# Giving the low parts of the weights of four weight flows to GpSimd

**Trace summary.** One profiled execution on the slowest core, in us unless ns is written; L12 is line 12 of the kernel. 1 busy time (PEld: TensorE's weight loads), 2 busy tenths in 40 slices (PEclk: granted clock), 3 DMA queues, 4 the chain that ended last, 5 costly groups with the idle time before them and its releaser, 6 DMA issues. The chain is left out here.

```text
span 4378.0 us, 46946 instructions
## 1 busy us (share of the span) xinstructions
PE 3967.9 (91%) x18490; PEld 3231.8 (74%) x18490; DVE 2112.8 (48%) x3248; ACT 1442.6 (33%) x2243; POOL 301.8 (7%) x192
## 2 busy tenths in 40 slices
PE   9997779998899868987889998999998997888998
PEld 7885667887788757776767776777887886666787
DVE  3334563444533445554354555665446564233563
ACT  2222444443322332222333333333332322444332
POOL 0000000000000000002445550000000000000000
PEclk9998989999999989998999999999999999898999
DMA  4332102222233210001112223223332332110332
GB/s 146 97 94 60 34 34 92 79 85 87 82 97 97 81 62 27 26 15 49 61 58 77 81 73 97 89 87 97 95 105 62 96 97 71 54 42 20 106 97 87
DMA packets 94319, 328.05 MB, mean 75 GB/s; under 512 B 10416, under 2 KB 11440, under 8 KB 93744
## 3 DMA queue, kind: packets, MB, share of 16 engines
q1 hardware_dynamic: 94128, 325.40, 23.8%
HBM read 319.06 MB, written 6.29 MB: 74 GB/s over the span
## 5 line engine op out<-in xcount | busy, mean ns | idle before, releaser
L1135 DVE TENSOR_TENSOR s_w_lo<-s_w_raw,s_w_hi 128x1024 fp32r<-128x1024 f32 (+2 forms) x394 | 471.6, 1197 | 651.8 <-ACT s_w_hi L1128 649.1
L1155 PE MATMUL s_acc<-xn_hi,s_w_hi 128*128 128x512 f32 x1744 | 688.5, 395 | 52.1 <-DVE s_w_lo L1135 24.1
L1155 PE MATMUL s_acc<-xn_lo,s_w_hi 128*128 128x512 f32 x1744 | 682.7, 391 | 0.0
L1155 PE MATMUL s_acc<-xn_hi,s_w_lo 128*128 128x512 f32 x1744 | 682.1, 391 | 0.0
L1128 ACT ACTIVATE s_w_hi<-s_w_raw 128x1024 fp32r<-128x1024 f32 (+2 forms) x394 | 405.5, 1029 | 550.2 <-PE s_acc L1155 433.7
L1155 PEld LDWEIGHTS s_acc<-xn_hi,s_w_hi 128*128 128x128 f32 x1744 | 329.6, 189 | 135.6 <-DVE s_w_lo L1135 32.6
L1155 PEld LDWEIGHTS s_acc<-xn_lo,s_w_hi 128*128 128x128 f32 x1744 | 329.9, 189 | 68.8 <-issue 1.2
L1155 PEld LDWEIGHTS s_acc<-xn_hi,s_w_lo 128*128 128x128 f32 x1744 | 329.6, 189 | 68.9
L1155 PE MATMUL s_acc<-hidden_hi,s_w_hi 128*128 128x512 f32 x784 | 305.2, 389 | 1.0 <-DVE s_w_lo L1135 1.0
L1155 PE MATMUL s_acc<-hidden_hi,s_w_lo 128*128 128x512 f32 x784 | 305.1, 389 | 0.0
L1155 PE MATMUL s_acc<-hidden_lo,s_w_hi 128*128 128x512 f32 x784 | 305.1, 389 | 0.0
(11 more groups left out here) (679 smaller groups left out, 7698.6 us busy)
## 6 DMA issues: line engine op xcount, KB each, us to landing
s_w_raw<-in_f_up SPq DMA_DIRECT2D x132, 512.0 KB, 3.8
s_w_raw<-in_g_up SPq DMA_DIRECT2D x64, 512.0 KB, 3.7
s_w_raw<-in_f_down SPq DMA_DIRECT2D x48, 512.0 KB, 3.5
hg_w_raw<-in_hg_w SPq DMA_DIRECT2D x32, 512.0 KB, 4.0
s_w_raw<-in_g_down SPq DMA_DIRECT2D x32, 512.0 KB, 3.7
fox_w_raw<-in_fox_w SPq DMA_DIRECT2D x27, 512.0 KB, 3.6
hg_w_raw<-in_mg_w SPq DMA_DIRECT2D x24, 512.0 KB, 3.8
br_w_raw<-in_mg_w SPq DMA_DIRECT2D x22, 512.0 KB, 3.5
```

The costliest lines, as they stand in the source:

```text
L1135: dve.tensor_tensor(self.lo[:, s % self.SLOTS, 0:cols], self.raw[:, s % self.RAW, 0:cols], self.hi_value[:, s % self.SLOTS, 0:cols], ALU.s ...
L1155: last = pe.matmul(out, w[:, slot, tile_cols(k)], v[:, p.k0 + k, :], start=p.start and k == 0 and n == 0, stop=p.stop and k == p.kt - 1 an ...
```

**Starting point.**

| what | value |
|---|---|
| time, median of three runs | 4382.58 us |
| time of the profiled execution | 4379.85 us |
| its span | 4378.0 us |
| mean granted TensorE clock | 0.959 of full speed |
| TensorE busy | 3967.9 us (91%) |
| VectorE busy | 2112.8 us (48%) |
| of it, low parts of the flows' weights, 394 pieces | 471.6 us |
| ScalarE busy | 1442.6 us (33%) |
| GpSimd busy | 301.8 us (7%) |

**Reference program.**

```python
def swiglu(x, w1, w3, w2):                       # first block, twice, inner width 2816
    return (jax.nn.silu(x @ w1) * (x @ w3)) @ w2

# second block, inner width 2816: gate and value both pass a causal convolution of three taps
u = rms_norm(h, ffn_norm_g[l])
gate, val = _split(causal_dwconv(u @ ffn_up[l], ffn_conv_w[l], ffn_conv_b[l]), (D_FF, D_FF))
h = h + (jax.nn.silu(gate) * val) @ ffn_down[l]
```

**Patch.** The subtraction is taken out of VectorE's list, in the epilogues and at the start of each stage, and GpSimd gets a list of its own in each of the four stages: for every piece in order it waits for the rounding and subtracts. The operation, its operands, its buffers and its semaphores stay as they were, and so does ScalarE's rounding. One core of the diff; the same three lines for GpSimd are added in all four stages:

```diff
-    def rest(self, dve, s):
-        if s >= len(self.sources):
-            return
-        cols = self.sources[s].shape[-1]
-        dve.wait_ge(self.rounded, s + 1)
-        dve.tensor_tensor(self.lo[:, s % self.SLOTS, 0:cols], self.raw[:, s % self.RAW, 0:cols],
-                          self.hi_value[:, s % self.SLOTS, 0:cols], ALU.subtract).then_inc(self.parted, 1)
+    def rests(self, pool):
+
+        for s, source in enumerate(self.sources):
+            cols = source.shape[-1]
+            pool.wait_ge(self.rounded, s + 1)
+            pool.tensor_tensor(self.lo[:, s % self.SLOTS, 0:cols], self.raw[:, s % self.RAW, 0:cols],
+                               self.hi_value[:, s % self.SLOTS, 0:cols], ALU.subtract).then_inc(self.parted, 1)
...
             if side < len(self.taps):
                 dve.tensor_tensor(pad[:, 2:], self.acc(t, side), self.rs[:, :], ALU.mult).then_inc(self.padded, 1)
-                self.flow.rest(dve, s + self.flow.SLOTS)
                 w, b, out = self.taps[side]
                 dve.wait_ge(self.tapped, self.count(t, side))
...
+            @block.gpsimd
+            def _(pool):
+                f.rests(pool)
+
             @block.vector
             def _(dve):
                 q = InOrder(dve, f.dchain)
-                f.rest_first(dve)
```

More of the change, by code:

```diff
@@ L1140, in round_first @@
             self.round(act, s)
-    def rest_first(self, dve):
-        for s in range(self.SLOTS):
-            self.rest(dve, s)
     def products(self, pe, s, out, p, ks, fresh):
@@ L1715, in vector @@
                         dve.bn_stats(self.rows[:, t, 6 * r:6 * r + 6], self.v[:, TT * r:TT * (r + 1), t, :]).then_inc(f.done, 1)
-                f.rest(dve, self.s0 + self.PIECES * r + j + f.SLOTS)
 class Gate:
@@ L2880, in _ @@
                 q = InOrder(dve, f.dchain)
-                f.rest(dve, 0)
                 split.vector(dve, 0)
-                f.rest(dve, 1)
                 for k in range(1, DT):
                     split.vector(dve, k)
-                f.rest(dve, 2)
                 up.vector(dve, q)
```

**Forecast.** TensorE was taken as busy almost throughout, with VectorE the limit only in the second block's convolved feed-forward. Terms -23 + 5 - 2 = -20 us gave 4362 us, 8 times in 10 between 4354 and 4374.

**Effect.** The kernel needs nearly the same time, 0.16% less.

The change takes 4376.9 us (median of 20 runs, 4372.61 to 4388.74) against 4385.53 us before (20 runs, 4378.75 to 4392.96). The ratio is 0.9984, with a 95% interval from 0.9977 to 0.999: by the ratio about 7 us faster (0.0016 x 4385.53), where 20 were forecast.

What follows compares the result with a forecast made beforehand.

Steps and rivals of the forecast that it cites:

- The gain: Second block's convolved feed-forward: VectorE is relieved, TensorE becomes the limit, and 16 to 24 us go, 23 taken.
- +5 us: Stage starts: slower GpSimd subtraction bare, 1.2 us in each of three or four, a little more for the last merger.
- The strongest way to a slower end: Convolved feed-forward: GpSimd and VectorE hold each other up on memory, 22 tiles cost 17 us, kernel 4404; chance slower 0.06.
- the 8 us reckoned for VectorE's tile: Convolved feed-forward: after the change VectorE needs about 8 us a tile, against 12.13 from pad to pad before.
- Norms may return 2 us: Ends of projections: VectorE does one subtraction less before its next step at a few norms, perhaps 2 us back.

**Why the prediction was wrong.**

**The gain was forecast rightly.** The step said that VectorE limits the second block's convolved up projection with its two subtractions a tile, and that 16 to 24 us go when they do. The tile went from 12.13 to 10.88 us, the stretch from 260.6 to 240.3 us, and with GpSimd in this projection alone the kernel took 4362.28 us, 23 us less than before (ratio 0.9947).

**The cost was not.** The step that failed was the "+5 us" for openings, reckoned as 1.2 us of longer subtraction in three or four of them and a little for the last merger. With GpSimd everywhere but in that projection the kernel lost 17 us (ratio 1.0038, 1.0024 to 1.0052). This is the main cause of the small result: GpSimd's subtractions where TensorE waits for low parts or for VectorE cost 17 us instead of 5, and -23 + 17 = -6 us, against a measured ratio of 0.9984, -7 us. Where the cost arises was shown by giving the pieces of the openings and mergers back to VectorE: 4363.94 us, although GpSimd kept 324 of the 362 wide low parts.

What the term was made of, by the traces before and after:

- The longer subtraction itself: 8.5, 7.9 and 8.2 us of TensorE's wait at three stage starts became 9.6, 8.9 and 9.3, and 1.1 us in the second up projection became 2.3. That is 4.4 us, near the forecast. The GPSIMD Engine Reference of the Trainium skill (3.1, elementwise side by side) gives a float32 tensor_tensor 1.96 times VectorE's time; this trace agrees, with 2.44 to 2.49 us against 1.22.
- The last merger and the projection behind it: 5.5 us more, from 85.6 to 91.1. VectorE runs the merger's chain there, four steps a tile behind which TensorE's next projection waits, and steps that took 0.69 us took up to 2.71. TensorE then stood 4.9 us for merged tiles and 2.7 us for a low part, where it had stood 1.1 and 1.7. A part of the 5.5 us is the clock: in the 6 us that begin in those waits the granted clock was 0.72 on average, as the first row below shows, that is, part of them at 1.2 GHz; the same step before had 1.00, 2.4 GHz. That is worth at most 6.00 x 0.28 = 1.7 us.
- The first feed-forward: 2.7 us more up to its first matmul on hidden tiles (251.1 us before, 251.0 to 252.0 in the runs in which VectorE made the first pieces of this stage, 253.8 after). Seven splits of the input by VectorE took 8.23 us from the first's start to the last's end, 4.29 before.

Windows of the kernel after and of the kernel before, six microseconds at the start of the projection behind the merger (PEclk is the third column from the end):

```profile
2716.00:2722.00 6.00, 4.17 (x11) 3.06 (x12) 3.37 (x7) 0.79 (x2) 0.00 (x0) 0.72 0.27 87
```

```profile
2700.00:2706.00 6.00, 4.93 (x22) 3.78 (x21) 4.66 (x7) 2.63 (x4) 0.00 (x0) 1.00 0.49 155
```

These make 12.6 us of the 17, which are themselves known only as 10.5 to 22.8 us. The 1.2 us of the second up projection may be too few: from its first matmul to the first one on its hidden tiles it took 245.7 us in the two kernels in which GpSimd made the low parts at its start, and 242.5 to 243.6 us in the four others. Where the rest arises stays open.

**The strongest way to a slower end was the right mechanism at the wrong place.** It said that GpSimd's and VectorE's operations hold each other up, and priced that in the convolved up projection, at 17 us. They do: a product in that tile takes 2.77 instead of 0.69 us. But the 8 us reckoned for VectorE's tile were 2.8 us below TensorE's 10.8; the hold-up takes 2.1 of these, VectorE still waits 0.7 us for TensorE in each tile, and it costs nothing. It costs where VectorE's result is what TensorE waits for, and that place was left out of its price. That the hold-up needs no wait on GpSimd's results was shown by subtractions without a use, put beside the last merger of the kernel before: 9 us slower (ratio 1.0021, 1.0012 to 1.003), with VectorE's additions at 1.29 instead of 0.69 us.

The trace of the kernel before showed the hold-up already, in the recurrences ahead of the last merger, where GpSimd makes low parts of its own. One step of VectorE takes 0.75 us in 22 of its 36 places there and 1.41 to 2.77 us in the other 14. One of them, with GpSimd's subtraction beside it; it ends 0.54 us after GpSimd does:

```profile
2451.26 2.77 DVE L677 SCALAR_TENSOR_TENSOR sd_conv<-inbox_a,column,sd_conv 128x512 f32<-128x512 f32 x1
```

```profile
2450.76 2.73 POOL L1986 TENSOR_TENSOR br_w_lo<-br_w_raw,br_w_hi 128x1024 fp32r<-128x1024 f32 x1
```

So the size of the hold-up could have been read before the change was run.

The Trainium skill states the rule on its page SBUF — State Buffer, section "Who interferes with whom": a port pair is shared by VectorE and GpSimd and held by one of them for a whole instruction, and "A DVE instruction with at most one SBUF input, outside the 2-port perf modes, does not contend with GpSimd". The trace agrees on both sides: steps that read two tiles of SBUF end 0.54 to 0.56 us after GpSimd's subtraction, while the step that reads an accumulator of the matmuls keeps its 0.68 us beside it. The copy, which was held up too, fits the rule if it runs in such a mode; no row shows its mode.

**"Norms may return 2 us"** found no support. Of the stretches that lead over such a norm to the next projection only one became shorter, from the second block's down projection to the one behind it (120.9 us before, 119.7 after), and it is just as short with GpSimd in the convolved up projection alone.

How the 5.5 us of the merger split between the longer subtraction and the hold-up stays open. TensorE's waits there point to the hold-up, with 3.8 us more for merged tiles and 1.0 us more for low parts, but no run parts the two. With the unused subtractions the same stretch lost more (8.8 us); there VectorE also kept its own subtractions.

**What to carry to other kernels.**

Work that is moved from VectorE to GpSimd leaves VectorE's list but not its path to memory: every step of VectorE that reads two SBUF tiles may wait for a whole GpSimd operation. So move it only in the stretch where VectorE is the limit and the results have slack, and leave it on VectorE at stage openings and in chains for which TensorE waits; here that was worth a ratio of 0.9953 against 0.9984. And price a rival mechanism in every stretch that the change touches, not only in the one that the gain comes from; a stretch of the old trace in which both engines already work side by side has that price.

**What the runs showed of the hardware that was not expected.**

- The hold-up goes to the end of the other's operation: VectorE's step of 0.69 us on two tiles took up to 2.85 us beside GpSimd's subtractions of 2.4 to 2.8 us, and ended 0.54 to 0.56 us after them. A copy of float32 that reads only one tile is held up as well (from 0.43 to 1.40 us beside the unused subtractions, ending 0.28 us after); a step that reads an accumulator of the matmuls, in PSUM, is not (0.68 us).
- GpSimd pays too, but little: its subtraction took 2.34 us where VectorE had nothing to do, at the start of the kernel, and 2.80 us in the convolved up projection, where it begins while a step of VectorE on two tiles still runs (2893.25 us, the step's end at 2893.79).
